# Attention inside an encoder layer: column sums taken for four key tiles at a time, over eight probability tiles, and the second w_ada stream taken in half the space

## Chip, cores and metric

The kernel runs on 8 cores of one Trainium2 chip. The metric is the device time of one launch in microseconds, taken on the slowest core. Each core works on one of four sequences and owns one half of its positions (2048 of 4096); cores do not exchange data.

## What is computed

One bidirectional encoder layer, width 1024, 4 sequences of 4096 positions. The parts that matter here:

```python
mod = silu(c) @ w_ada + b_ada                  # 6 x 1024 columns: sh1 sc1 g1 sh2 sc2 g2
h = rmsnorm(x) * (1 + sc1) + sh1
q, k, v, z, xbc, dt = split(h @ w_in)          # 4 heads, each with two maps of width 64
p = softmax(q k^T / 8)                         # per head two maps p1, p2 over 4096 keys
a = p1 - lam * p2                              # differential attention
o = rmsnorm(a @ v, subln_w) * (1 - lam_init)   # per head, width 128
x = x + g1 * (concat(o, ssm) @ w_out)          # ssm: a Mamba-2 branch, computed before attention
h = rmsnorm(x) * (1 + sc2) + sh2
x = x + g2 * conv_glu_ffn(h)                   # 2816 wide, then a final rmsnorm
```

## The kernel before

Five stages follow each other: `front` (projections, rope), `ssd` (the Mamba-2 scan), `attention`, `oproj` (output projection, residual and second norm) and `ffn`. The instruction order of every engine is written out by hand; semaphores (`Sig`) tie the engines together, and `s.at(i)` is the value after event i.

**Attention.** The 2048 own queries are split into 4 groups of 512; with 4 heads that makes 16 units `u`. A unit walks over 32 key tiles of 128 keys; `n = 32*u + kt` numbers the steps. In step n TensorE first makes the scores of step n+2 (`s_mm`, line 1662: two matmuls of 64 rows, one for each map, 512 queries each, which run side by side), then adds the product of V and the probabilities of step n into two PSUM banks (`pv_mm`, line 1701: two matmuls of 128x128, one after the other). ScalarE turns the scores of a step, 128x1024 in two banks, into bf16 probabilities in one of `NPT` tiles `PT` (line 1749, Exp). There are two pairs of score banks, so the scores of step n+2 need the Exp of step n. The softmax denominators are sums over keys: a matmul with a block of ones of 128x32 puts them into 32 partitions of a third bank. Before the change four such matmuls (two key tiles x two maps, in four column groups of the array, line 1709) follow every second step; they run side by side, and partitions 32k hold partial sums that `dve_recip` adds. A fourth bank takes `pe_ms` (line 1645, three matmuls of the same 32-column form, placed behind step 27 of a unit), which sums squares for the norm of the unit before.

**Per unit, around the matmuls.** When a unit has ended, VectorE copies its banks (`dve_copy`, lines 1794, 1795, 1798). SyncE's queue (SP) carries the row statistics through DRAM to lay them out again: sums out and in (`sp_sums`: dsum to esum, esum to t), reciprocals out and back as a broadcast to 128 partitions (`sp_recip`: rr to erec, erec to r, 512 KB), mean squares (`sp_ms`: dsum to ems, ems to m) and the norm factors (`sp_rstd`: rs to ers, ers to rsb, 256 KB). VectorE uses them in `dve_recip`, `dve_mix` (which combines the two maps and squares, ending in `sqs` at line 1826) and `dve_att`. `pe_ms(u-1)` waits for `sqs` of unit u-1. SP issues in this order for a unit: `sp_sums(u)`, `sp_rstd(u-1)`, `sp_recip(u)`, `sp_ada` twice, `sp_ms(u)`.

**The second w_ada stream.** Columns 2048 to 6143 of `w_ada` are multiplied by silu(c) on VectorE and accumulated into `adas` [128, 4096] during units 0 to 7. Before: 16 loads of [128, 8, 256] (1 MB each, rows of 1 KB) into two buffers `wab`, each used by 8 instructions of 256 columns (line 1772); two loads per unit. The first two are issued before unit 0 ends.

**oproj.** The kernel adds tiles of x to the projected mix. Four x tiles (`xt`) lie in the space of `wab`, and all four are loaded in unit 8. The statistics of the last unit run inside `oproj`: `sp_prog` begins with `sp_recip(15)`, then per tile t a load of x tile t+4 (opx) and a store of the sum (x1s), and behind t = 6 `sp_ms(15)`. VectorE takes tiles 0, 1, 2, then the first part of the last mix, and goes on in turns. TensorE does eight tiles and then waits for `ms_cp(15)` and for the diagonal matrices `dg` of `ln_pe(0)` (line 158), which VectorE makes behind `last_ms`.

Of the kernel before, what the change touches and what calls it, by code (L numbers as in the profile page):

```python
# [6 lines left out]
F32 = mybir.dt.float32; BF16 = mybir.dt.bfloat16; I32 = mybir.dt.int32  # L7
# [1481 lines left out]
def attention(c):  # L1489


    nc, m = c.nc, c.m
    pe, act, dve, pool, sp = c.pe, c.act, c.dve, c.pool, c.sp
    pb, ps, attT = c.pb, c.ps, c.attT
    kT = m.sb("kT", [128, 4, T], BF16); qT = m.sb("qT", [128, 4, NOWN], BF16); vA = m.sb("vA", [128, 32, 512], BF16)
    qTh = m.sb("qTh", [128, 4], BF16); qB = m.sb("qB", [128, 4, 2], BF16)
    NPT = 4
    woutb = c.woutb = m.top("woutb", [128, 8, D], BF16)
    o1s = [m.top(f"o1{i}", [128, 512], F32) for i in range(2)]; c.off_o1 = m.hi; o2 = m.top("o2", [128, 512], F32); dsum = m.top("dsum", [128, 512], F32)
    r12 = m.top("r12", [128, 2, 512], F32); c.off_r12 = m.hi; rsb = m.top("rsb", [128, 512], F32)  # L1500
# [28 lines left out]
    c.xt = [nc.alloc_sbuf_tensor_at(f"opx{i}", [128, D], F32, offset=c.off_wab + 4 * D * i) for i in range(4)]  # L1529
# [8 lines left out]
    def bank(role, u):  # L1538
        return pb[4 + (role - u) % 4]
# [34 lines left out]
        sp.dma_start(out=rsb[:], in_=c.ers_d[u:u + 1, :].to_broadcast([128, 512])).then_inc(rs_in.s, 16)  # L1574

    def sp_ada(i):
        if i >= 16:
            return
        if i >= 2:
            sp.wait_ge(ada_s.s, ada_s.at(8 * (i - 2) + 7))  # L1580
        sp.dma_start(out=wab[i % 2][:], in_=wav[:, :, 2048 + i * 256:2048 + (i + 1) * 256]).then_inc(w_in[i % 2].s, 16)

    def sp_prog():
        for s in c.kv_done:
            sp.wait_ge(s.s, s.base)

        sp.wait_ge(c.yo_mm.s, c.yo_mm.at(31))
        sp.wait_ge(c.ssd_mm.s, c.ssd_mm.at(c.ssd_last))
        kv = c.kT_d.rearrange("(h p) t -> p h t", p=128); qv = c.q_d.rearrange("(h p) t -> p h t", p=128)
        vv = c.v_d.rearrange("(t p) e -> p t e", p=128)  # L1590
        sp.dma_start(out=qT[:, :, 0:512], in_=qv[:, :, 0:512]).then_inc(q_in[0].s, 16)
        sp.dma_start(out=kT[:, 0, :], in_=kv[:, 0, :]).then_inc(k_in[0].s, 16)
        for i in range(4):
            if i > 0:
                sp.wait_ge(v_in[i - 1].s, v_in[i - 1].at(0))
            sp.dma_start(out=vA[:, i * 8:(i + 1) * 8, :], in_=vv[:, i * 8:(i + 1) * 8, :]).then_inc(v_in[i].s, 16)
        for h in range(1, 4):
            sp.dma_start(out=kT[:, h, :], in_=kv[:, h, :]).then_inc(k_in[h].s, 16)
        sp.dma_start(out=qT[:, :, 512:NOWN], in_=qv[:, :, 512:NOWN]).then_inc(q_in[1].s, 16)
        for h in range(4):  # L1600
            sp.dma_start(out=qTh[:, h:h + 1], in_=c.qh_d[h * 128:(h + 1) * 128, :]).then_inc(qh_in.s, 16)
        sp.wait_ge(c.yo_mm.s, c.yo_mm.at(32))
        sp_ada(0); sp_ada(1)
        sp.wait_ge(ad_z.s, ad_z.at(0))
        sp.dma_start(out=adas[0:1, :].rearrange("p (a n) -> p a n", a=4), in_=c.bada_d[:, 2 * D:6 * D].rearrange("p (a n) -> p a n", a=4)).then_inc(b_in.s, 16)
        for u in range(NU):
            sp_sums(u)
            if u > 0:
                sp_rstd(u - 1)
# [38 lines left out]
    def pe_prog():  # L1648
# [42 lines left out]
        def pv_mm(n):  # L1691
            u, kt = divmod(n, 32)
            h = units[u][1]; i = n
            if kt == 0 and u > 1:
                pe.wait_ge(ms_cp.s, ms_cp.at(u - 2))
            if u == 0 and kt % 8 == 0:
                pe.wait_ge(v_in[kt // 8].s, v_in[kt // 8].at(0))
            for sub in range(2):
                if kt == 0 and u > 0 and sub == 1:
                    pe.wait_ge(o_cp.s, o_cp.at(3 * u - 3))  # L1700
                ins = pe.matmul(bank(sub, u)[:, :], lhsT=vA[:, kt, h * 128:(h + 1) * 128], rhs=PT[i % NPT][:, sub * 512:(sub + 1) * 512], start=kt == 0, stop=kt == 31)  # L1701
            if kt == 31:
# [59 lines left out]

    def dve_ada(i):

        dve.wait_ge(w_in[i % 2].s, w_in[i % 2].at(i // 2))
        cols = adas[:, i * 256:(i + 1) * 256]
        if i == 0:
            dve.wait_ge(b_in.s, b_in.at(0))
        for kc in range(8):
            if kc > 0:  # L1770
                dve.wait_ge(ada_s.s, ada_s.at(8 * i + kc - 1))
            dve.scalar_tensor_tensor(out=cols, in0=wab[i % 2][:, kc, :], scalar=c.cact[:, kc:kc + 1], in1=cols, op0=ALU.mult,  # L1772
                                     op1=ALU.add).then_inc(ada_s.s, 1)
# [12 lines left out]
    def dve_copy(u):  # L1786
# [59 lines left out]
    def dve_prog():  # L1846
        for u in range(NU):
# [42 lines left out]
def oproj(c):  # L1890
# [550 lines left out]
```

## Time and profile before

| | us |
|---|---|
| median of 3 runs (1791.58 to 1798.35) | 1792.25 |
| the profiled execution, its own time | 1790.94 |
| its span on core 3, the slowest | 1789.7 |
| TensorE busy in that span | 1621.7 (91%) |
| ScalarE busy | 1047.7 (59%) |
| VectorE busy | 898.8 (50%) |
| attention, from the first scores to the last (core 3) | 638.5 to 1179.2 |

The profile is one execution, shown for the slowest core. Shares over the whole span mix stages with different limits; attention must be read from stretches inside it. Start times are microseconds from the first instruction. Rows that TensorE's matmuls give are pipelined: a duration is longer than the time until the next can start, so times are taken from start to start.

### The profile page before, as it was taken

The page shows a single profiled execution, that of the slowest core. Times are in us where ns is not written, and L with a number is a line of the kernel's source. Part 1 is how long each engine was busy: PE and PEld are TensorE (multiplying, and loading weights), DVE is VectorE, ACT ScalarE, POOL GpSimd, SP SyncE. Part 2 cuts the span into 40 slices and gives each one's busy share as a digit, 9 for nine tenths or more (in the row PEclk, how much of TensorE's full clock was granted, in tenths as well). Part 3 has the DMA queues.
Part 4 walks back from the last instruction along what each step waited for, and adds up shares of the span by engine and source line. Part 5 has one row for each costly group of instructions (what it writes and reads, how often), then busy time and mean ns, then how long its engine had stood idle before and what let it go on. Part 6 is the DMA issues. An engine that isn't in the chain of part 4 may idle for free.

```text
span 1789.7 us, 26752 instructions; the slowest of 8 cores (1772.7 to 1789.7 us)
## 1 busy us (share of the span) xinstructions
PE 1621.7 (91%) x9443; PEld 704.4 (39%) x9443; DVE 898.8 (50%) x1404; ACT 1047.7 (59%) x1419; POOL 163.5 (9%) x178
## 2 busy tenths in 40 slices
PE   4799899897777679999999999997899999999998
PEld 1466555443333312222223322244554444444443
DVE  1234467757887814445542232255545554456544
ACT  0345577544654579999998899952344541354511
POOL 0000010011111100000000000000023320022200
PEclk8799999999998989999999999998999999999999
DMA  9945255132000076342311100136369992387722
GB/s 238 195 140 191 59 58 67 36 93 54 10 24 25 24 245 146 84 113 67 104 47 65 39 21 19 38 76 179 124 100 107 113 105 94 106 81 73 71 71 94
DMA packets 191203, 160.87 MB, mean 90 GB/s; under 512 B 119154, under 2 KB 166898, under 8 KB 190563
## 3 DMA queue, kind: packets, MB, share of 16 engines
q0 software_dynamic: 118608, 40.92, 21.0%
q1 hardware_dynamic: 68308, 114.04, 20.6%
q10 hardware_dynamic: 4160, 4.19, 0.9%
q8 instruction: 82, 1.34, 0.3%
q14 instruction: 45, 0.37, 0.1%
HBM read 171.92 MB, written 28.12 MB: 112 GB/s over the span
## 4 chain that ended last, share of the span: by engine, by line
PE 79%; DVE 7%; ACT 4%; issue 4%; DMA 3%; SPq 1%; POOL 0%; DVEq 0%; ACTq 0%; POOLq 0%
PE ps L1701 15%; PE ps L1662 9%; PE ps L2226 9%; PE ps L2207 9%; PE ps L2215 8%; PE ps L158 5%; PE ps L1709 5%; PE ps L453 4%; PE ps L1034 3%; DMA wabh<-w_ada 2%; PE ps L1979 2%; PE ps L431 2%; PE ps L415 1%; PE ps L1027 1%; PE ps L1187 1%
## 5 line engine op out<-in xcount | busy, mean ns | idle before, releaser
L1749 ACT ACTIVATE PT<-ps 128x1024 bf16<-128x1024 f32 x512 | 499.5, 1020 | 37.6 <-PE ps L1662 14.9
L1701 PE MATMUL ps<-PT,vA 128*128 128x512 bf16 x1024 | 313.1, 385 | 1.5
L1662 PE MATMUL ps<-qT,kT 64*128 64x512 bf16 x1024 | 200.6, 389 | 5.8 <-DVE y L1448 4.4
L2207 PE MATMUL ps<-h2T,wgb 128*128 128x512 bf16 (+1 forms) x880 | 163.3, 336 | 1.9 <-DVEq L65 1.1
L2226 PE MATMUL ps<-wfob,actT 128*128 128x512 bf16 x704 | 153.8, 382 | 7.5 <-DVE actT L2277 7.5
L2215 PE MATMUL ps<-h2T,wub 128*128 128x512 bf16 x704 | 159.1, 379 | 0.0
L1662 PEld LDWEIGHTS ps<-qT,kT 64*128 64x128 bf16 x1024 | 49.1, 93 | 173.3 <-issue 173.3
L2247 ACT ACTIVATE facc<-facc 128x1024 f32<-128x1024 f32 x44 | 46.5, 1057 | 116.5 <-DVE facc L2266 116.5
L2207 PEld LDWEIGHTS ps<-h2T,wgb 128*128 128x128 bf16 x880 | 76.1, 97 | 91.2 <-issue 4.1
L2226 PEld LDWEIGHTS ps<-wfob,actT 128*128 128x128 bf16 x704 | 69.1, 98 | 92.1 <-issue 10.5
L1701 PEld LDWEIGHTS ps<-PT,vA 128*128 128x128 bf16 x1024 | 59.7, 97 | 114.9 <-issue 114.9
L1709 PE MATMUL ps<-PT,ones_b 128*32 128x512 bf16 x1024 | 102.4, 390 | 0.0
L2215 PEld LDWEIGHTS ps<-h2T,wub 128*128 128x128 bf16 x704 | 67.0, 98 | 78.1 <-issue 0.4
L2253 ACT ACTIVATE fraw<-ot 128x1024 f32<-128x1024 f32 x16 | 16.9, 1058 | 132.5 <-DVE ot L2288 132.5
L2277 DVE TENSOR_TENSOR actT<-ps,facc 128x512 bf16<-128x512 f32 x88 | 56.7, 686 | 45.6 <-ACT facc L2247 45.6
L2240 ACT ACTIVATE fraw<-ps 128x512 f32<-128x512 f32 (+1 forms) x110 | 53.2, 506 | 41.2 <-PE ps L2207 41.2
L2264 DVE SCALAR_TENSOR_TENSOR facc<-fraw,pc,facc 128x1024 f32<-128x1024 f32 x44 | 56.4, 1281 | 39.3 <-ACT facc L2245 39.3
L1034 PE MATMUL ps<-hTw,wA 128*128 128x512 bf16 x256 | 65.5, 408 | 7.5 <-DVEq L65 7.5
L1709 PEld LDWEIGHTS ps<-PT,ones_b 128*32 128x32 bf16 x1024 | 26.2, 92 | 109.0 <-issue 109.0
L1772 DVE SCALAR_TENSOR_TENSOR adas<-wab,cact,adas 128x256 f32<-128x256 f32 x128 | 61.8, 483 | 11.7
L1830 DVE COPY dsum<-ps 96x512 f32<-96x512 f32 x16 | 11.0, 686 | 112.9 <-PE ps L1645 112.9
L2168 POOL DMA_DIRECT2D wgb<-w_ffn_in x42 | 37.1, 884 | 293.3 <-PE ps L2215 282.7
(339 smaller groups left out, 2347.9 us busy)
## 6 DMA issues: line engine op xcount, KB each, us to landing
wab<-w_ada SPq DMA_DIRECT2D x18, 1024.0 KB, 9.9
xt<-x SPq DMA_DIRECT2D x32, 512.0 KB, 7.7
wgb<-w_ffn_in POOLq DMA_DIRECT2D x44, 256.0 KB, 4.7
wub<-w_ffn_in POOLq DMA_DIRECT2D x44, 256.0 KB, 5.8
r<-erec SPq DMA_DIRECT2D x16, 512.0 KB, 4.2
opx<-x SPq DMA_DIRECT2D x16, 512.0 KB, 7.3
x1s<-x1t SPq DMA_DIRECT2D x16, 512.0 KB, 8.9
xr<-x1s SPq DMA_DIRECT2D x16, 512.0 KB, 3.2
```

The source lines that it names most:

```text
L158: ins = pe.matmul(c.pb[n.banks[kc % 4]][:, i * 128:(i + 1) * 128], lhsT=src(4 * gi + i)[:, kc * 128:(kc + 1) * 128], rhs=n.dg[(4 * gi + i) ...
L453: ins = pe.matmul(bank(k)[:, 0:c1 - c0], lhsT=wxb[u % 3][:, kc, :], rhs=src[:, kc, c0:c1], start=kc == 0, stop=kc == 7)
L1034: ins = pe.matmul(b[:, :], lhsT=wA[:, kc, ch * 128:(ch + 1) * 128], rhs=hTw[:, kc, g * 512:(g + 1) * 512], start=kc == 0, stop=kc == 7)
L1662: ins = pe.matmul(pb[2 * (n % 2) + sub][:, :], lhsT=kT[prt, h, kt * 128:(kt + 1) * 128], rhs=qT[prt, h, qg * 512:(qg + 1) * 512], start=Tr ...
L1701: ins = pe.matmul(bank(sub, u)[:, :], lhsT=vA[:, kt, h * 128:(h + 1) * 128], rhs=PT[i % NPT][:, sub * 512:(sub + 1) * 512], start=kt == 0, ...
L1709: ins = pe.matmul(bank(2, u)[32 * k:32 * k + 32, :], lhsT=ones_b[:, 0:32], rhs=src, start=kt == 1, stop=kt == 31)
L1749: act.activation(out=PT[n % NPT][:], in_=ps[:, b:b + 1024], func=AF.Exp, scale=0.125)._wait_ge(sc_ok.s, sc_ok.at(n)).then_inc(pt_ok.s, 1)
L1772: dve.scalar_tensor_tensor(out=cols, in0=wab[i % 2][:, kc, :], scalar=c.cact[:, kc:kc + 1], in1=cols, op0=ALU.mult, op1=ALU.add).then_inc( ...
L2207: ins = pe.matmul(pb[k % 2][:, 0:r1 - r0], lhsT=wgb[wj][:, kc, :], rhs=h2T[:, kc, t0 - 1 + r0:t0 - 1 + r1], start=kc == 0, stop=kc == 7)
L2215: ins = pe.matmul(pb[2 + ug][:, :], lhsT=wub[wj][:, kc, :], rhs=h2T[:, kc, t0 + ug * 512:t0 + (ug + 1) * 512], start=kc == 0, stop=kc == 7)
L2226: ins = pe.matmul(pb[4 + hf + 2 * (t % 2)][:, :], lhsT=actT[:, j, ti * 128:(ti + 1) * 128], rhs=wfob[:, j, hf * 512:(hf + 1) * 512], start ...
L2277: dve.tensor_tensor(out=actT[:, j, ug * 512:(ug + 1) * 512], in0=pb[2 + ug][:, :], in1=acc[aj][:, ug * 512:(ug + 1) * 512], op=ALU.mult)._ ...
```

## The change

It does two things. (1) The sums over keys are taken every fourth step instead of every second, eight matmuls in a row instead of four, with `NPT` = 8 probability tiles (8 KB more per partition). ScalarE's wait for a free tile is then for a group of four. (2) To make the room, `wab` becomes two tiles of [128, 1024] (8 KB instead of 16 KB per partition): 32 loads of 512 KB with rows of 4 KB, one VectorE instruction of 1024 columns for each. Four loads per unit: two are issued ahead of `sp_recip(u)`, two behind it. VectorE takes two of its four instructions of a unit ahead of `dve_recip`, one behind it and one in the middle of `dve_mix`. Only two x tiles now fit where `wab` was; x tiles 2 and 3 go to the space of `kT`/`qT`, and are loaded at the start of SP's program of `oproj`, ahead of `sp_recip(15)`, once the last scores are done.

```diff
-    NPT = 4
+    NPT = 8
-    wab = [m.sb(f"wab{i}", [128, 8, 256], F32) for i in range(2)]
+    wab = [m.sb(f"wab{i}", [128, 1024], F32) for i in range(2)]
 def sp_ada(i):
-        if i >= 16:
+        if i >= 32:
             return
         if i >= 2:
-            sp.wait_ge(ada_s.s, ada_s.at(8 * (i - 2) + 7))
-        sp.dma_start(out=wab[i % 2][:], in_=wav[:, :, 2048 + i * 256:2048 + (i + 1) * 256]).then_inc(w_in[i % 2].s, 16)
+            sp.wait_ge(ada_s.s, ada_s.at(i - 2))
+        kc, cb = i % 8, i // 8
+        sp.dma_start(out=wab[i % 2][:], in_=c.wada_d[kc * 128:(kc + 1) * 128, 2048 + cb * 1024:2048 + (cb + 1) * 1024]).then_inc(w_in[i % 2].s, 16)
 # sp_prog, unit u
+            sp_ada(4 * u + 2)
+            sp_ada(4 * u + 3)
             sp_recip(u)
-            sp_ada(2 * u + 2)
-            sp_ada(2 * u + 3)
+            sp_ada(4 * u + 4)
+            sp_ada(4 * u + 5)
             sp_ms(u)
             if u == 8:
-                sp.wait_ge(ada_s.s, ada_s.at(127))
-                for t in range(4):
+                sp.wait_ge(ada_s.s, ada_s.at(31))
+                for t in range(2):
 # pv_mm
-            if kt % 2 == 1:
-                if kt == 1 and u > 0:
+            if kt % 4 == 3:
+                if kt == 3 and u > 0:
                     pe.wait_ge(o_cp.s, o_cp.at(3 * u - 2))
-                for k in range(4):
-                    src = PT[(i - 1 + k // 2) % NPT][:, (k % 2) * 512:(k % 2 + 1) * 512]
-                    ins = pe.matmul(bank(2, u)[32 * k:32 * k + 32, :], lhsT=ones_b[:, 0:32], rhs=src, start=kt == 1, stop=kt == 31)
+                for k in range(8):
+                    g = k % 4
+                    src = PT[(i - 3 + k // 2) % NPT][:, (k % 2) * 512:(k % 2 + 1) * 512]
+                    ins = pe.matmul(bank(2, u)[32 * g:32 * g + 32, :], lhsT=ones_b[:, 0:32], rhs=src, start=kt == 3 and k < 4, stop=kt == 31 and k >= 4)
 # act_prog
-            if n >= NPT and n % 2 == 0:
-                act.wait_ge(pv_rd.s, pv_rd.at((n - NPT) // 2))
+            if n >= NPT and n % 4 == 0:
+                act.wait_ge(pv_rd.s, pv_rd.at((n - NPT) // 4))
 # dve_ada: one instruction of 1024 columns instead of eight of 256
+        dve.scalar_tensor_tensor(out=cols, in0=wab[i % 2][:], scalar=c.cact[:, kc:kc + 1], in1=cols, op0=ALU.mult, op1=ALU.add).then_inc(ada_s.s, 1)
 # dve_prog, unit u < 8
-                dve_ada(2 * u)
+                dve_ada(4 * u)
+                dve_ada(4 * u + 1)
             dve_recip(u)
-                dve_ada(2 * u + 1)
+                dve_ada(4 * u + 2)
             for k in range(4):
                 dve_mix(u, k)
+                if u < 8 and k == 1:
+                    dve_ada(4 * u + 3)
 # oproj, sp_prog
+        sp.wait_ge(c.sc_ok.s, c.sc_ok.at(c.pt_last))
+        for t in (2, 3):
+            sp.dma_start(out=xt[t][:], in_=c.x_d[t * 128:(t + 1) * 128, :]).then_inc(x_in[t].s, 16)
         c.last_recip_io()
```

## Rows read from the trace of the kernel before

**Rows 1.** The profile's page: head and TensorE's share.
```profile
span 1789.7 us, 26752 instructions; the slowest of 8 cores (1772.7 to 1789.7 us)
...
PE 1621.7 (91%) x9443; PEld 704.4 (39%) x9443; DVE 898.8 (50%) x1404; ACT 1047.7 (59%) x1419; POOL 163.5 (9%) x178
```

**Rows 2.** The list of cores: span and mean granted clock.
```profile
core 7: 1789.3 us, clock 0.964
```

**Rows 3.** Stretch 840 to 880: busy by engine, clock, DMA share, GB/s.
```profile
840.00:880.00 40.00, 39.79 (x238) 10.16 (x237) 20.89 (x45) 37.52 (x41) 0.00 (x0) 1.00 0.24 75
```

**Rows 4.** The chain that ended last, inside 641 to 1182 alone.
```profile
by line: PE ps L1701 51.1%; PE ps L1662 30.5%; PE ps L1709 15.6%; PE ps L1673 0.8%; PE ps L1685 0.8%; PE ps L1645 0.6%; issue 0.3%; PE ps L1687 0.2%; PE ps L1987 0.1%; PE ps L1275 0.0%; PE ps L1729 0.0%
```

**Rows 5.** TensorE in order of time: start, us, what; end of unit 2.
```profile
769.07 0.40 PE L1709 MATMUL ps<-PT,ones_b 128*32 128x512 bf16 x4
769.40 0.39 PE L1662 MATMUL ps<-qT,kT 64*128 64x512 bf16 x2
769.72 0.61 PE L1701 MATMUL ps<-PT,vA 128*128 128x512 bf16 x2
770.26 0.39 PE L1662 MATMUL ps<-qT,kT 64*128 64x512 bf16 x2
...
771.12 0.40 PE L1709 MATMUL ps<-PT,ones_b 128*32 128x512 bf16 x4
771.35 0.39 PE L1645 MATMUL ps<-sqs,ones_b 128*32 128x512 bf16 x3
771.66 0.39 PE L1662 MATMUL ps<-qT,kT 64*128 64x512 bf16 x2
...
776.09 0.87 PE L1701 MATMUL ps<-PT,vA 128*128 128x512 bf16 x2
776.89 0.39 PE L1662 MATMUL ps<-qT,kT 64*128 64x512 bf16 x2
```

**Rows 6.** Exp and scores in order of time; idle before and its releaser last.
```profile
639.66 1.00 ACT L1749 ACTIVATE PT<-ps 128x1024 bf16<-128x1024 f32 x1
...
640.91 0.61 PE L1662 MATMUL ps<-qT,kT 64*128 64x512 bf16 x2 [1.35 <-ACT PT L1749]
...
740.87 1.94 ACT L1749 ACTIVATE PT<-ps 128x1024 bf16<-128x1024 f32 x2
...
744.80 0.39 PE L1662 MATMUL ps<-qT,kT 64*128 64x512 bf16 x2
...
745.23 1.94 ACT L1749 ACTIVATE PT<-ps 128x1024 bf16<-128x1024 f32 x2 [0.17 <-PE ps L1662]
```

**Rows 7.** Statistics of unit 1: SP's issues, then VectorE.
```profile
716.85 0.32 SPq L1553 DMA_DIRECT2D erec<-rr  x1
721.73 0.34 SPq L1557 DMA_DIRECT2D r<-erec  x1
...
726.97 0.69 DVE L1816 TENSOR_TENSOR o<-o,r 128x512 f32<-128x512 f32 x1 [4.71 <-DMA r<-erec]
...
738.50 0.69 DVE L1830 COPY dsum<-ps 96x512 f32<-96x512 f32 x1 [6.41 <-PE ps L1645]
```

**Rows 8.** The same copy behind pe_ms for units 0 and 2.
```profile
705.29 0.69 DVE L1830 COPY dsum<-ps 96x512 f32<-96x512 f32 x1 [0.67 <-PE ps L1645]
...
771.78 0.69 DVE L1830 COPY dsum<-ps 96x512 f32<-96x512 f32 x1 [4.67 <-PE ps L1645]
```

**Rows 9.** A VectorE group of 1024 columns, and the stretch 1209 to 1226.
```profile
L2264 DVE SCALAR_TENSOR_TENSOR facc<-fraw,pc,facc 128x1024 f32<-128x1024 f32 x44 | 56.4, 1281 | 39.3 <-ACT facc L2245 39.3
...
1209.00:1226.00 17.00, 9.74 (x46) 4.07 (x44) 11.56 (x16) 4.60 (x8) 0.00 (x0) 0.91 1.14 327
```

**Rows 10.** The start of oproj: SP, VectorE, TensorE.
```profile
1218.67 1.17 SPq L1562 DMA_DIRECT2D ems<-dsum  x3
...
1228.91 0.16 DVE L1836 TENSOR_TENSOR rs<-m 32x16 f32<-32x16 f32 x1 [7.66 <-DMA m<-ems]
...
1230.41 10.31 PE L158 MATMUL ps<-dg,x1t 128*128 128x128 f32 x64 [11.15 <-DVE dg L146]
```

More of the change, by code:

```diff
@@ L1494, in attention @@
     pb, ps, attT = c.pb, c.ps, c.attT
-    kT = m.sb("kT", [128, 4, T], BF16); qT = m.sb("qT", [128, 4, NOWN], BF16); vA = m.sb("vA", [128, 32, 512], BF16)
+    c.off_kT = m.lo; kT = m.sb("kT", [128, 4, T], BF16); qT = m.sb("qT", [128, 4, NOWN], BF16); vA = m.sb("vA", [128, 32, 512], BF16)
     qTh = m.sb("qTh", [128, 4], BF16); qB = m.sb("qB", [128, 4, 2], BF16)
-    NPT = 4
+    NPT = 8
     woutb = c.woutb = m.top("woutb", [128, 8, D], BF16)
@@ L1505, in attention @@
     c.off_wab = m.lo
-    wab = [m.sb(f"wab{i}", [128, 8, 256], F32) for i in range(2)]
+    wab = [m.sb(f"wab{i}", [128, 1024], F32) for i in range(2)]
     oh = m.sb("oh", [128, 16], F32); ah = m.sb("ah", [128, 4], F32); sqh = m.sb("sqh", [128, 4], F32); rsh = m.sb("rsh", [128, 4], F32)
     ones_b = m.top("ones_b", [128, 128], BF16)
-    wav = c.wada_d.rearrange("(kc p) n -> p kc n", p=128)
     adas = c.adas
@@ L1528, in attention @@
     c.wo_in = Sig(nc, "wout_in", 16)
-    c.xt = [nc.alloc_sbuf_tensor_at(f"opx{i}", [128, D], F32, offset=c.off_wab + 4 * D * i) for i in range(4)]
+    c.xt = [nc.alloc_sbuf_tensor_at(f"opx{i}", [128, D], F32, offset=(c.off_wab if i < 2 else c.off_kT + 4 * D + 16 * NQ - 8 * D) + 4 * D * i) for i in range(4)]
     c.x_in = [dsig(f"opx_in{i}") for i in range(4)]
@@ L1763, in dve_ada @@
     def dve_ada(i):
+        kc, cb = i % 8, i // 8
         dve.wait_ge(w_in[i % 2].s, w_in[i % 2].at(i // 2))
-        cols = adas[:, i * 256:(i + 1) * 256]
+        cols = adas[:, cb * 1024:(cb + 1) * 1024]
         if i == 0:
             dve.wait_ge(b_in.s, b_in.at(0))
[L1769 to L1773, printed above, removed]
+        else:
+            dve.wait_ge(ada_s.s, ada_s.at(i - 1))
+        dve.scalar_tensor_tensor(out=cols, in0=wab[i % 2][:], scalar=c.cact[:, kc:kc + 1], in1=cols, op0=ALU.mult, op1=ALU.add).then_inc(ada_s.s, 1)
     def dve_halo():
@@ L1797, in dve_copy @@
             dve.wait_ge(ms_out.s, ms_out.at(3 * u - 1))
-        dve.tensor_copy(out=dsum[:], in_=bank(2, u)[:, :])._wait_ge(pv_rd.s, pv_rd.at(16 * u + 15)).then_inc(o_cp.s, 1)
+        dve.tensor_copy(out=dsum[:], in_=bank(2, u)[:, :])._wait_ge(pv_rd.s, pv_rd.at(8 * u + 7)).then_inc(o_cp.s, 1)
     def dve_recip(u):
@@ L1882, in attention @@
     c.at_ok, c.o_cp, c.ada_s, c.pv_rd, c.ah_ok, c.ms_cp, c.sum_in, c.pt_ok, c.sq_ok, c.pt_last = at_ok, o_cp, ada_s, pv_rd, h_cp, ms_cp, sum_in, pt_ok, sq_ok, N - 1
-    c.NU = NU
-    c.old = old + c.older + [s.close(n) for s, n in ((init, 1), (attz, 1), (sc_ok, N), (h_z, 1), (h_q, 2), (h_s, 1), (h_p, 1), (pv_o, NU), (ad_z, 1), (h_pv, 1), (h_sq, 1), (h_ms, 1), (h_me, 1), (h_ln, 1), (h_rs, 1))]
-    c.old16 = old16 + [s.close(n) for s, n in [(x, 1) for x in k_in + v_in + q_in] + [(qh_in, 4), (b_in, 1)] + [(x, 8) for x in w_in]] + c.kv_done
+    c.NU = NU; c.sc_ok = sc_ok
+    c.old = old + c.older + [s.close(n) for s, n in ((init, 1), (attz, 1), (h_z, 1), (h_q, 2), (h_s, 1), (h_p, 1), (pv_o, NU), (ad_z, 1), (h_pv, 1), (h_sq, 1), (h_ms, 1), (h_me, 1), (h_ln, 1), (h_rs, 1))]
+    c.old16 = old16 + [s.close(n) for s, n in [(x, 1) for x in k_in + v_in + q_in] + [(qh_in, 4), (b_in, 1)] + [(x, 16) for x in w_in]] + c.kv_done
 def oproj(c):
@@ L1896, in oproj @@
     xt = c.xt
+    assert m.lo == c.off_kT + 4 * D + 16 * NQ + 16 * (NQ % 2), (m.lo, c.off_kT)
+    m.sb("opx_place", [128, 2 * D], F32)
     hsts = m.sb("hsts", [1, 4], F32); t8 = m.sb("t8", [128, 8], F32)
@@ L1989, in pe_prog @@
     def pe_prog():
-        pe.wait_ge(c.ada_s.s, c.ada_s.at(127))
+        pe.wait_ge(c.ada_s.s, c.ada_s.at(31))
         pe.wait_ge(c.ms_cp.s, c.ms_cp.at(c.NU - 2))
```

## The prediction

> **What bounds the kernel now.** I read the page first: TensorE is busy for 91% of a span of 1789.7 us [rows 1]. That is an average, so the next view is a stretch inside attention. In 40 us TensorE is busy for 39.79, ScalarE for 37.52 and VectorE for 20.89, at the full granted clock of 1.00 [rows 3]. The chain of waits inside 641 to 1182 says the same: 97% of it is matmuls of three lines (V products 51.1%, scores 30.5%, column sums 15.6%), and ScalarE does not appear [rows 4]. So attention is bound by TensorE, with ScalarE close behind, and whatever the change takes from TensorE's loop comes off the end, until ScalarE or a wait takes over.
>
> Then the order of time. Two steps take 771.12 - 769.07 = 2.05 us [rows 5]: column sums 0.33, then twice scores 0.32 and V products 0.54. Line 1709's four matmuls run side by side and each streams 512 columns, as do the two of line 1662; the V pair runs one after the other, so one stream costs 0.54 - 0.32 = 0.22 us, and about 0.11 us is left over in each of the five groups. That 0.11 is paid wherever the form of the matmul changes (32 columns, 64 rows, 128x128).
>
> **Part 1, eight sums in a row.** Per four steps the streams stay the same and one change of form out of ten goes. The trace has this very case: at step 27 a second round of 32-column matmuls stands behind the first, starting 771.35 - 771.12 = 0.23 later, and the next scores start at 771.66, so both rounds take 0.54 against 2 x 0.33 apart [rows 5]. Saved: 0.12, or 0.11 by the streams; I take 0.11 of 4.10, in 8 x 16 = 128 groups: 14.1 us. Bounds: 0 if the second round cost a full 0.33, and 15.4 at 0.12.
>
> The Trainium skill (TensorEngine Tiling, Key Properties) says that a change of tiling mode drains the engine, while another tile of the same mode does not. By that rule too one drain in ten goes, and the left-over of 0.11 us per group agrees with it.
>
> ScalarE must now be followed step by step, as the sums are bunched. An Exp starts 745.23 - 744.80 = 0.43 after its scores start, when it waits for them; back to back it follows the one before by 1.94 - 1.02 = 0.92 and lasts 1.02; and the scores that wait for an Exp start 640.91 - 640.66 = 0.25 after its end [rows 6]. Put the first scores behind the sums at 0: the others can start at 0.86, 1.72 and 2.58, and the next four at 3.99. The first Exp starts at 0.43 and ends at 1.45, so the scores at 1.72 may go from 1.70 on. The second starts at 1.35, ends at 2.37 and frees the scores at 2.62, not 2.58: TensorE waits 0.04. The third ends at 3.29 and is early enough. So four steps take 4.03, and 0.07 is kept. The 0.25 comes from one wait at a low clock; with 0.20 or less nothing is lost, with 0.30 about 0.09 per four steps. In the two units with halo work the steps are longer and the 0.11 is kept.
>
> The boundary gains as well. The first V product of a unit waits for the copy of the bank before: the pair lasts until the next scores 776.89 - 776.09 = 0.80 instead of 0.54 [rows 5], a stall of 0.26 in each of 15 boundaries. The last group of sums stands between the end of the V products and this wait, and is 0.21 longer now; that 0.21 hides in the stall, so it doesn't have to be paid: 15 x 0.21 = 3.2 us. ScalarE's wait for a free tile of PT is for sums that ended four steps ago: nothing.
>
> Sum for TensorE: 14 units x 8 x 0.07 = 7.8, two halo units x 8 x 0.11 = 1.8, boundaries 3.2: 12.8, rounded to 13 since the 0.07 is a rounded 0.075. Ends: 7 (0.09 lost of each 0.11) and 18 (nothing lost).
>
> **Part 2, the w_ada stream.** VectorE's instructions grow from 256 to 1024 columns; the nearest row is 1281 ns [rows 9], so 32 of them are 41 us. VectorE has room [rows 3], so this by itself is worth nothing. What counts is the chain of statistics that `pe_ms` waits for, since a TensorE queue that waits there stops everything. Its spare time is the idle time ahead of the copy at line 1830, less 0.43 us from `pe_ms` to that copy (771.35 to 771.78) [rows 5, 8] and some 0.15 of signalling: 5.8 us in unit 1 [rows 7], 4.1 in unit 2 and 0.1 in unit 0 [rows 8].
>
> What is moved into it: SP issues two loads (1.05 MB) between rsb and erec. In unit 1 erec is issued at 716.85 and r, which waits for erec's completion, at 721.73, and the mix starts at 726.97 [rows 7]: erec already sits behind the broadcast rsb in SP's queue, and it will now sit behind 1.05 MB more. At 327 GB/s, the rate of a stretch with full DMA engines [rows 9], that is 3.2 us. SP's own issuing hides under it. One VectorE instruction in the middle of the mix adds 1.28. TensorE arrives about 0.8 earlier. What may come back is that r is followed by 0.5 MB instead of 2.1 MB; I take 0 to 1 us for it. Shift against the spare time: 4.3 to 5.3 us. Unit 1 holds, unit 2 is short by 0.2 to 1.2, the rest of units 3 to 7 hold; for all of them 0.5 us. Unit 0 has no spare time, but the two loads in front of its sums are 1.05 MB shorter in all, which gives 3.2 back: short by 1 to 2, I take 1.3. Ends for part 2: 0, and 9 (three more us on every one of the later units of core 3 that have the least).
>
> The Trainium skill (DMA: Bandwidth & Descriptors, Queues, rings and completion order) says that on each DMA engine descriptors are consumed in ring order; by that rule erec does wait for both loads. Its fit of 2.0 us plus bytes over 436 GB/s would be an estimate of 4.4 us for 1.05 MB from rest, and 2.4 without the fixed part; the sum goes by the row.
>
> **Part 3, x tiles 2 and 3.** In unit 8 two loads fewer, hidden before and now. In `oproj` the same 1.05 MB now goes ahead of the last `sp_recip`, and so of all that follows it in the queue. There the queue matters: `ems` is issued at 1218.67, TensorE has idled 11.15 us when it starts at 1230.41, and VectorE waited 7.66 of that for m from ems [rows 10]. From 1209 to 1226 the DMA engines are full (share 1.14) [rows 9], so work put in ahead comes out at the end: 1.05 MB at 327 GB/s is 3.2 us, less what fits into the quiet time around erec; I take 2.7. Ends 0 and 4. VectorE's use of x tile 2 comes later than its landing.
>
> **Sum.** -13 + 0.5 + 1.3 + 2.7 = -8.5. The profiled execution took 1790.94 (span 1789.7 [rows 1]), 1.3 below the median. 1792.25 - 8.5 = 1783.7; I say 1783.5. Core 7 is as slow as core 3 [rows 2], so both must gain; the loop is the same on both. Less than 0.5% (9 us) is within what a measurement of this kernel can tell from no change, and the forecast lies at that edge.
>
> **Rivals.**
> - A, the loop keeps all: the 0.04 wait isn't there and the loads hide in the quiet time. -18 + 0 + 0 + 1 gives 1775. For it: ScalarE has no share in the chain of attention [rows 4]. Against it: the arithmetic of the Exps leaves no slack. Chance 0.22.
> - B, the sums give nothing: the second round reloads the four column groups and costs a full 0.33, or ScalarE's hand-over is longer than 0.30. Then 0 to -3 for the loop, -3 boundary, +4.5: 1791. Against it stands the pair at 771.12 and 771.35 [rows 5]. Chance 0.10.
> - C, the statistics become the bound: if two loads delay erec by 6 instead of 3.2 us, the shift is 8 and units 1 to 7 fall short by 2 to 4 each [rows 7, 8], some 20 us, and unit 0 by 4: -13 + 24 + 3 = +14, 1806. It decides from a delay of about 5 us on; spare times of 4 to 6 us speak against it. Chance 0.06. A milder form, a total of 5 us of stalls more than I take, gives 1789: chance 0.16.
> - The forecast, 1779 to 1786: chance 0.46.
>
> **Range and chances.** 1774 to 1791 leaves out C and the outer parts of A and B. Faster by over 0.5% (below 1783.3): A and somewhat over half of the forecast, 0.50. Within 0.5%: the rest of it, B and the milder C, 0.44. Slower: 0.06.
>
> **What would show it.** After the change four steps between two groups of sums should take 4.03 us (4.10 before); a unit some 32.4 to 32.5 instead of 33.3; the groups of line 1709 eight matmuls in 0.54; idle time of TensorE ahead of line 1662 named ScalarE, some hundredths of a us at a time; the first V pair of a unit 0.59 instead of 0.80; the idle time at line 1830 down to 1 or 2 us in unit 1, and TensorE idle ahead of line 1645 in units 0 and 2; ems to m longer by 2.7. Wrong it would be if sums cost 0.66 per group, if the mean unit is below 32.2 (no hand-over wait), or if TensorE waits ahead of line 1645 in every unit.

## The result

| | before | after |
|---|---|---|
| median over 20 executions each | 1793.67 us | 1787.24 us |
| ratio | | 0.9968, 95% interval 0.9954 to 0.9982 |

The change makes the kernel 0.32% faster: 5.7 us, between 3.2 and 8.2. (The ratios compare fast runs alone; in slow runs the cores of one die take several per cent longer at a lower granted clock, and the medians of all executions, here and below, include them.) The forecast was 8.5 us of gain, 1783.5 of 1792.25, with a range of 1774 to 1791. The time lies in that range, but on the other side of the 0.5% line from where I had put the slightly larger chance, and 1.2 us above the band of 1779 to 1786 to which I had given 0.46.

The profiled execution of after took 1787.2 us. Its page, head, the share of each engine and two groups (line, operation, shapes, count, busy time and mean, idle time before it and its releaser):

```profile
span 1785.9 us, 26496 instructions; the slowest of 8 cores (1764.0 to 1785.9 us)
...
PE 1615.6 (90%) x9443; PEld 700.9 (39%) x9443; DVE 877.5 (49%) x1308; ACT 1034.3 (58%) x1419; POOL 163.3 (9%) x178
...
L1752 ACT ACTIVATE PT<-ps 128x1024 bf16<-128x1024 f32 x512 | 486.1, 1028 | 37.6 <-PE ps L1664 36.0
...
L1775 DVE SCALAR_TENSOR_TENSOR adas<-wab,cact,adas 128x1024 f32<-128x1024 f32 x32 | 41.0, 1283 | 41.3 <-DMA wab<-w_ada 40.5
```

Against [rows 1], TensorE has the same 9443 matmuls and 6 us less busy time. The w_ada instruction costs 1283 ns, as the 1281 of [rows 9]. VectorE idles another 41.3 us ahead of these instructions, 40.5 of it waiting for their loads.

**The loop.** TensorE in order of time around the end of unit 4 (the counterpart of [rows 5]):

```profile
805.18 0.61 PE L1712 MATMUL ps<-PT,ones_b 128*32 128x512 bf16 x8
805.62 0.39 PE L1647 MATMUL ps<-sqs,ones_b 128*32 128x512 bf16 x3
805.94 0.39 PE L1664 MATMUL ps<-qT,kT 64*128 64x512 bf16 x2
...
806.80 0.39 PE L1664 MATMUL ps<-qT,kT 64*128 64x512 bf16 x2
...
807.66 0.39 PE L1664 MATMUL ps<-qT,kT 64*128 64x512 bf16 x2
...
808.56 0.39 PE L1664 MATMUL ps<-qT,kT 64*128 64x512 bf16 x2
...
809.42 0.61 PE L1712 MATMUL ps<-PT,ones_b 128*32 128x512 bf16 x8
809.97 0.39 PE L1664 MATMUL ps<-qT,kT 64*128 64x512 bf16 x2
810.29 0.66 PE L1703 MATMUL ps<-PT,vA 128*128 128x512 bf16 x2
810.88 0.39 PE L1664 MATMUL ps<-qT,kT 64*128 64x512 bf16 x2
```

Eight sums take 809.97 - 809.42 = 0.55 us. From the scores at 805.94 the others follow at 0.86, 1.72, 2.62 and 4.03: the 0.04 us wait sits at the fourth scores, where the working of the Exps had put it, and four steps take 4.03 instead of 4.10. The first V pair of the next unit lasts 810.88 - 810.29 = 0.59 where it had been 0.80.

VectorE and ScalarE in the list of waits, 643 to 1172 (engine, line, releaser: us in total, times, longest), and below them the VectorE row of before, 641 to 1182:

```profile
DVE dsum L1832 <- PE ps L1647: 92.1, 15, 12.1
...
ACT PT L1752 <- PE ps L1664: 36.0, 116, 0.6
```
```profile
DVE dsum L1830 <- PE ps L1645: 112.9, 15, 12.7
```

TensorE has no entry for ScalarE there except one of 1.4 us at the very first steps, so the 0.04 us is read from start times alone; of the sign "idle time named ScalarE" the list shows nothing. VectorE's idle time ahead of the copy behind `pe_ms` has shrunk but it is still there in every unit from 0 to 14: the statistics came in time.

**Statistics of unit 4.** SP's queue, then VectorE (as [rows 7], three units later):

```profile
817.01 0.34 SPq L1573 DMA_DIRECT2D rsb<-ers  x1
817.44 0.86 SPq L1581 DMA_DIRECT2D wab<-w_ada  x2
818.39 0.38 SPq L1552 DMA_DIRECT2D erec<-rr  x1
824.84 0.33 SPq L1556 DMA_DIRECT2D r<-erec  x1
...
823.19 1.28 DVE L1775 SCALAR_TENSOR_TENSOR adas<-wab,cact,adas 128x1024 f32<-128x1024 f32 x1 [5.50 <-DMA wab<-w_ada]
...
829.47 0.69 DVE L1818 TENSOR_TENSOR o<-o,r 128x512 f32<-128x512 f32 x1 [4.34 <-DMA r<-erec]
...
838.51 0.69 DVE L1832 COPY dsum<-ps 96x512 f32<-96x512 f32 x1 [2.85 <-PE ps L1647]
```

From erec to r it is 6.45 us where it was 4.88, and 2.85 us of idle time are left at the copy. Over all cores and units 1 to 7 the medians are 6.4 against 3.0, and the chain from the copy of a unit's banks to the end of its `sqs` is 4.05 us longer (24.2 against 20.2).

**The start of oproj.** SP, VectorE, TensorE on core 0 (as [rows 10]):

```profile
1179.63 0.34 SPq L1573 DMA_DIRECT2D rsb<-ers  x1
1180.06 0.86 SPq L1949 DMA_DIRECT2D opx<-x  x2
1181.01 0.38 SPq L1552 DMA_DIRECT2D erec<-rr  x1
1187.36 0.33 SPq L1556 DMA_DIRECT2D r<-erec  x1
...
1212.16 0.91 SPq L1561 DMA_DIRECT2D ems<-dsum  x3
...
1224.54 0.16 DVE L1838 TENSOR_TENSOR rs<-m 32x16 f32<-32x16 f32 x1 [9.94 <-DMA m<-ems]
...
1226.04 9.68 PE L158 MATMUL ps<-dg,x1t 128*128 128x128 f32 x64 [13.42 <-DVE dg L146]
```

VectorE waits 9.94 us for m instead of 7.66, TensorE 13.42 instead of 11.15. r is issued 7.7 us behind rsb.

And a thing I had not looked for: TensorE's granted clock drops here, and for longer than before. Two rows of after, then the one of before in which it happens (start:end, length, busy time of PE, PEld, DVE, ACT, POOL, granted clock, DMA share, GB/s). In before the five microseconds on either side of it have a clock of 1.00:

```profile
1185.00:1190.00 5.00, 5.00 (x28) 3.90 (x28) 2.21 (x5) 1.15 (x2) 1.12 (x2) 0.65 0.42 107
1190.00:1195.00 5.00, 5.00 (x17) 1.87 (x16) 1.33 (x2) 0.00 (x0) 2.38 (x3) 0.67 0.90 231
```
```profile
1195.00:1200.00 5.00, 5.00 (x21) 2.38 (x21) 1.87 (x5) 0.58 (x2) 3.50 (x4) 0.66 0.88 155
```

**Where the time went.** One execution varies by some us from core to core, so I read the same marks on all eight cores of every profile and took medians. In us:

| | ratio to before (95%) | first to last scores | last scores to `ln_pe(0)` | TensorE idle ahead of it | issue of rsb to issue of r, oproj |
|---|---|---|---|---|---|
| before | | 540.9 | 49.9 | 9.9 | 3.6 |
| after | 0.9968 (0.9954 to 0.9982) | 527.7 | 54.8 | 12.9 | 7.8 |
| sums_by_two | 1.0016 (0.9997 to 1.0034) | 540.8 | 54.4 | 14.2 | 7.9 |
| w_half_only | 0.9995 (0.9973 to 1.0018) | 540.8 | 50.3 | 10.3 | 3.7 |
| x_early | 0.9931 (0.9901 to 0.996) | 527.7 | 50.7 | 9.1 | 3.6 |
| x_five_early | 0.9913 (0.9882 to 0.9944) | 527.6 | 49.7 | 7.8 | 3.7 |
| x_behind | 0.995 (0.9923 to 0.9978) | 527.7 | 53.0 | 11.1 | 3.9 |
| x_on_act | 0.994 (0.9908 to 0.9971) | 528.0 | 50.6 | 8.8 | 3.7 |
| w_behind | one run, 1783.19 us | 529.3 | 53.6 | 10.2 | not read |
| exp_short | one run, 1779.74 us | 523.6 | 53.4 | 11.1 | not read |

Attention gives 13.2 us, and the start of `oproj` takes 4.9 of them back. Outside these two stretches the profiles differ as well: in that of after the first scores start 4.0 us later, and from `ln_pe(0)` to the end it takes 1.3 us more (medians of 558.7 against 557.4). No instruction changed there, and the cores of one profile differ by 13 us or more in the first and by 4 to 5 in the second.

### The profile page after: what moved, and what is told of

Read it like the earlier page. It is cut to its first block, busy times and chain, and to the rows that moved or that the text cites. A ratio compares the mean times of both kernels' runs of the same rounds, so it can differ in the third digit from the quotient of the medians.

```text
span 1785.9 us, 26496 instructions; the slowest of 8 cores (1764.0 to 1785.9 us)
## 1 busy us (share of the span) xinstructions
PE 1615.6 (90%) x9443; PEld 700.9 (39%) x9443; DVE 877.5 (49%) x1308; ACT 1034.3 (58%) x1419; POOL 163.3 (9%) x178
## 4 chain that ended last, share of the span: by engine, by line
PE 79%; DVE 7%; ACT 4%; issue 4%; DMA 4%; SPq 1%; POOL 0%; DVEq 0%; another core or an unknown queue 0%; ACTq 0%; POOLq 0%
PE ps L1703 15%; PE ps L1664 10%; PE ps L2236 9%; PE ps L2217 9%; PE ps L2225 8%; PE ps L158 5%; PE ps L453 4%; PE ps L1712 4%; PE ps L1034 3%; DMA wabh<-w_ada 2%; PE ps L1989 2%; PE ps L431 2%; PE ps L415 1%; PE ps L1027 1%; DMA wA<-w_in 1%
## 5 line engine op out<-in xcount | busy, mean ns | idle before, releaser
L1752 ACT ACTIVATE PT<-ps 128x1024 bf16<-128x1024 f32 x512 | 486.1, 1028 | 37.6 <-PE ps L1664 36.0
L1712 PE MATMUL ps<-PT,ones_b 128*32 128x512 bf16 x1024 | 78.7, 384 | 0.0
L2274 DVE SCALAR_TENSOR_TENSOR facc<-fraw,pc,facc 128x1024 f32<-128x1024 f32 x44 | 56.4, 1281 | 39.3 <-ACT facc L2255 39.3
L158 PE MATMUL ps<-dg,xt 128*128 128x128 f32 x512 | 60.4, 280 | 1.8 <-DVE dg L146 1.8
L1775 DVE SCALAR_TENSOR_TENSOR adas<-wab,cact,adas 128x1024 f32<-128x1024 f32 x32 | 41.0, 1283 | 41.3 <-DMA wab<-w_ada 40.5
L453 PE MATMUL ps<-hTw,wxb 128*128 128x512 bf16 (+1 forms) x320 | 58.9, 339 | 2.3 <-ACT raw L599 2.3
```

The costliest lines, as they stand in the source:

```text
L158: ins = pe.matmul(c.pb[n.banks[kc % 4]][:, i * 128:(i + 1) * 128], lhsT=src(4 * gi + i)[:, kc * 128:(kc + 1) * 128], rhs=n.dg[(4 * gi + i) ...
L453: ins = pe.matmul(bank(k)[:, 0:c1 - c0], lhsT=wxb[u % 3][:, kc, :], rhs=src[:, kc, c0:c1], start=kc == 0, stop=kc == 7)
L1712: ins = pe.matmul(bank(2, u)[32 * g:32 * g + 32, :], lhsT=ones_b[:, 0:32], rhs=src, start=kt == 3 and k < 4, stop=kt == 31 and k >= 4)
L2274: dve.scalar_tensor_tensor(out=acc[aj][:], in0=raw[:, 0:1024], scalar=pc[:, FCW + 3 * j:FCW + 3 * j + 1], in1=acc[aj][:], op0=ALU.mult, op ...
```

## Experiments

The first four stand against a before of 1795.82 us, the others against 1796.76. All diffs are against the changed kernel and shortened to the lines that matter.

**sums_by_two**: sums every second step, all else as changed.

```diff
-            if kt % 4 == 3:
-                for k in range(8):
+            if kt % 2 == 1:
+                for k in range(4):
-            if n >= NPT and n % 4 == 0:
+            if n >= NPT and n % 2 == 0:
```

> The changed kernel with the column sums taken for two key tiles again, four matmuls every second step; eight probability tiles, the w_ada stream and the x tiles as changed. If the loop's gain is all that the column sums bring (13 us), a unit takes 33.3 us again, attention from the first to the last scores 540.7, and the time is the kernel before plus what the rest costs, 4 to 5 us: ratio 1.002 to 1.003. If instead part of the 13 us came from the w_ada stream (fewer VectorE instructions, fewer waits), a unit stays below 33.2.

1799.91 us, ratio 1.0016. A unit takes 33.28 us again, as before, and attention 540.8. TensorE and SP in order of time (core 2):

```profile
806.31 0.40 PE L1711 MATMUL ps<-PT,ones_b 128*32 128x512 bf16 x4
...
808.36 0.40 PE L1711 MATMUL ps<-PT,ones_b 128*32 128x512 bf16 x4
...
1191.88 0.34 SPq L1573 DMA_DIRECT2D rsb<-ers  x1
...
1200.98 0.33 SPq L1556 DMA_DIRECT2D r<-erec  x1
```

Two steps take 2.05 us. So the whole gain of attention is that of the sums, and eight tiles of PT alone give nothing. The start of `oproj` stays 4.5 us longer than before, so this much of the loss has nothing to do with the sums. (On the core shown r comes later than on most; the median from rsb to r is 7.9.)

**w_half_only**: sums by two, four tiles of PT, and room for all four x tiles beside the halved `wab`, loaded in unit 8. (The diff leaves out the lines that it shares with sums_by_two.)

```diff
-    NPT = 8
+    NPT = 4
+    m.sb("opx_room", [128, 2 * D], F32)
-                for t in range(2):
+                for t in range(4):
-        for t in (2, 3):
-            sp.dma_start(out=xt[t][:], in_=c.x_d[t * 128:(t + 1) * 128, :]).then_inc(x_in[t].s, 16)
```

> The kernel before with the new w_ada stream alone: two wab tiles of 1024 columns, 32 loads, two of four ahead of sp_recip; four probability tiles, sums for two key tiles, and four x tiles loaded in unit 8 as before. My theory: the chain of statistics is 3 to 5 us longer but inside its spare time, so a unit takes 33.3 us, the time from the last scores to ln_pe(0) is 50 us as before, and the ratio is 1.000. Rival: the stream costs time by itself (TensorE idle ahead of the squares' sums in unit 0, or memory traffic), ratio 1.002.

1796.16 us, ratio 0.9995, with an interval from 4.8 us faster to 3.2 slower: the new w_ada stream costs nothing that can be measured, and attention takes 540.8 as before. In the units, from the issue of rsb to that of r it is as long as in after (8.80 us in one of the slowest core; medians 8.5 and 7.8), but between the end of `sqs` and `pe_ms` 2 to 3 us stay free in units 1 to 7. In `oproj` r is issued 3.7 us behind rsb and `ln_pe(0)` comes at 50.3. Against sums_by_two, at the same sums, the two x tiles (with the room for eight tiles of PT) cost 54.4 - 50.3 = 4.1 us.

**x_early**: x tiles 2 and 3 loaded during unit 14, into the part of `kT` that is no longer read by then.

```diff
+            if u == 13:
+                sp.wait_ge(sc_ok.s, sc_ok.at(32 * 14 - 1))
+                for t in (2, 3):
+                    sp.dma_start(out=c.xpre[t][:], in_=c.x_d[t * 128:(t + 1) * 128, :]).then_inc(c.x_in[t % 4].s, 16)
-        for t in (2, 3):
-            sp.dma_start(out=xt[t][:], in_=c.x_d[t * 128:(t + 1) * 128, :]).then_inc(x_in[t].s, 16)
```

> The changed kernel, but x tiles 2 and 3 are loaded during unit 14, into the part of kT that units 0 to 13 of the walk have finished with, instead of at the start of oproj ahead of the last sp_recip. Theory Q (the 1.05 MB put ahead in SP's queue costs about 3 us of the 5 us that the time from the last scores to ln_pe(0) has grown by, median of the cores 50.0 before and 54.8 after): that time falls back to about 52 (50 if the clock's part goes as well), and the ratio to the kernel before is about 0.995 or less, against 0.9968. Theory K (all 5 us come from TensorE's clock and from chance): that time stays at 54 to 55 and the ratio at 0.997.

1780.46 us, ratio 0.9931: 12.4 us of gain, about twice that of the change. Start of `oproj` on core 6:

```profile
1172.39 0.34 SPq L1574 DMA_DIRECT2D rsb<-ers  x1
...
1178.12 0.34 SPq L1557 DMA_DIRECT2D r<-erec  x1
...
1214.33 10.22 PE L158 MATMUL ps<-dg,x1t 128*128 128x128 f32 x64 [8.93 <-DVE dg L146]
```

`ln_pe(0)` comes 4.1 us earlier than in after. The two differences, 54.8 - 50.7 here and 54.4 - 50.3 above, agree; in the pair of after and x_early nothing but the two loads differs. I had expected 52, or 50 if the clock's part went as well; the stretch is 50.7 though `pe_ms(15)` comes as late as in after.

**x_five_early**: tiles 2 to 6 taken in the same way, 2 to 4 in unit 14 and 5 and 6 in unit 15, and not in `oproj`.

```diff
+                for t in (2, 3, 4):          # in unit 14
+                for t in (5, 6):             # in unit 15
-            if t + 4 < 16:
+            if 6 < t + 4 < 16:
```

> As x_early, but x tiles 2 to 6 are loaded early (2 to 4 in unit 14, 5 and 6 in unit 15), so that SP's queue carries 1.6 MB less at the start of oproj than the kernel before. Theory Q: the wait of TensorE ahead of ln_pe(0), 11.2 us before and 13.4 after the change, falls to 6 to 8 us, and the ratio to the kernel before is 0.992 to 0.993. Theory K: the ratio is that of x_early.

1779.63 us, ratio 0.9913, the fastest of all; its interval overlaps that of x_early. TensorE's wait falls to 7.8 us and the stretch by another 1.0. Three loads less (1.5 MB) ahead of m bring 1.0 us. What the rest of the wait consists of, stores or the round trip itself, was not tested.

**x_behind**: the same loads in `oproj`, but behind `sp_recip(15)`. The bytes are the same, only the order differs.

```diff
+        c.last_recip_io()
         for t in (2, 3):
             sp.dma_start(out=xt[t][:], in_=c.x_d[t * 128:(t + 1) * 128, :]).then_inc(x_in[t].s, 16)
-        c.last_recip_io()
```

> The changed kernel with SP's loads of x tiles 2 and 3 moved behind sp_recip(15), still ahead of the loop over tiles. If the cost is the delay of the reciprocals (erec and r behind the two loads), the time from the last scores to ln_pe(0) falls from 54.8 (median of the cores) to about 51. If it is that 1.05 MB more pass through full DMA engines before ems, whose place in the queue doesn't change, it stays at 54 to 55, and the last reciprocals alone come some 3 us earlier. I expect the second, with a ratio near that of the changed kernel (0.997).

1782.96 us, ratio 0.995. SP's queue and TensorE:

```profile
1183.12 0.34 SPq L1573 DMA_DIRECT2D rsb<-ers  x1
...
1187.46 0.34 SPq L1556 DMA_DIRECT2D r<-erec  x1
1187.89 0.87 SPq L1950 DMA_DIRECT2D opx<-x  x2
...
1226.92 9.38 PE L158 MATMUL ps<-dg,x1t 128*128 128x128 f32 x64 [10.80 <-DVE dg L146]
```

In the median r goes out 3.9 us behind rsb, nearly as before the change, yet `ln_pe(0)` comes at 53.0. I had expected 54 to 55: my theory that the bytes alone count, wherever they stand, is wrong for some 1.8 of the 4.1 us. These are the price of the order.

The order does not act, on most cores, through VectorE waiting for r. VectorE on core 0 and on core 2 of after, first instruction of the last mix:

```profile
1196.23 0.68 DVE L1818 TENSOR_TENSOR o<-o,r 128x512 f32<-128x512 f32 x1
```
```profile
1198.34 0.69 DVE L1818 TENSOR_TENSOR o<-o,r 128x512 f32<-128x512 f32 x1 [6.43 <-DMA r<-erec]
```

Five cores find r there, as core 0; three wait, 0.2, 1.3 and 6.4 us (in before and in x_behind none does). In the medians of after and x_behind alike the mix starts 25.5 us behind the last scores, `pe_ms(15)` comes at 37.9 and ems is issued at 41.4. The kernels part behind that: from the issue of ems to the use of m it takes 12.0 us in after, 10.2 in x_behind, 8.2 in x_early and 9.0 in before (13.4 in sums_by_two against 9.4 in w_half_only). SP waits for erec's completion before it issues r and all that follows, so a late erec pushes the broadcast r and the load of x tile 4 some 3 to 4 us closer to ems. That this is how the order costs its 1.8 us is my reading; no run separates it. The other 2.3 are the two loads themselves, in a time in which the DMA engines are filling.

The Trainium skill (DMA: Bandwidth & Descriptors, Queues, rings and completion order) states that descriptors are consumed in ring order, and that a DMA's semaphore increment lands only behind all earlier writes of that DMA engine. By that rule erec's completion, for which SP waits, comes behind both loads; the 7.8 us from rsb to r against 3.9 agree.

**x_on_act**: the same loads on ScalarE's queue, directly behind the last scores.

```diff
-        sp.wait_ge(c.sc_ok.s, c.sc_ok.at(c.pt_last))
-        for t in (2, 3):
-            sp.dma_start(out=xt[t][:], in_=c.x_d[t * 128:(t + 1) * 128, :]).then_inc(x_in[t].s, 16)
+        act.wait_ge(c.sc_ok.s, c.sc_ok.at(c.pt_last))
+        for t in (2, 3):
+            act.dma_start(out=xt[t][:], in_=c.x_d[t * 128:(t + 1) * 128, :]).then_inc(x_in[t].s, 16)
```

> The changed kernel with the loads of x tiles 2 and 3 issued by ScalarE, at the start of its part of oproj, so not in SP's queue but at the same time and through the same DMA engines. If order within SP's queue is what costs, the time from the last scores to ln_pe(0) falls to 51 or less; if the bytes through full engines cost, it falls only by what moves into the quiet time before erec (they are issued some 6 us earlier than by SP), 1 to 3 us. I expect 52 to 53.

1786.72 us, ratio 0.994. ScalarE's queue (core 1):

```profile
1166.78 0.35 ACTq L2042 DMA_DIRECT2D opx<-x  x1
...
1167.16 0.45 ACTq L2042 DMA_DIRECT2D opx<-x  x1
```

r goes out 3.7 us behind rsb and `ln_pe(0)` comes at 50.6, as with x_early, where I had expected 52 to 53. The loads are issued 0.5 us behind the last scores against 9.3 in after, where they stand in SP's queue behind waits for the statistics. They are also on another queue, and no run changes the queue alone; but x_early, on SP's own queue and earlier still, gives the same 50.7, so I take the time of the issue to be the cause. So the 2.3 us of bytes are no fixed price either; they are the price of issuing late. The timed ratio, with its wide interval, does not tell this kernel from x_behind; the reading rests on the marks in the traces.

**w_behind**: in the units, the two w_ada loads ahead of `sp_recip(u)` go behind it.

```diff
+            sp_recip(u)
             sp_ada(4 * u + 2)
             sp_ada(4 * u + 3)
-            sp_recip(u)
```

> The changed kernel with all four w_ada loads of a unit issued behind sp_recip. The prediction's price of two loads ahead of erec is 3.2 us in the chain of statistics. Then the spare time ahead of the squares' sums in units 1 to 7 grows from about 3 us (median over cores) by 2 to 3 us, part of the gain going back as r is followed by loads again; a unit still takes 32.45 us, since spare time was left. If the spare time doesn't grow, the loads cost the chain nothing and the longer chain comes from the VectorE instruction in the mix alone (1.3 us).

1783.19 us in one run. r goes out earlier by 3.8 us (9.4 instead of 13.3 behind the copy of the sums, medians of units 1 to 7), but `sqs` is ready only 0.5 us earlier. VectorE's queue on core 1 shows why:

```profile
825.17 1.29 DVE L1775 SCALAR_TENSOR_TENSOR adas<-wab,cact,adas 128x1024 f32<-128x1024 f32 x1 [9.37 <-DMA wab<-w_ada]
...
827.03 0.68 DVE L1818 TENSOR_TENSOR o<-o,r 128x512 f32<-128x512 f32 x1
```

The w_ada instruction that stands ahead of the mix now waits for a load that comes behind r, and the mix with it. I had expected 2 to 3 us more spare time and got about 0.5. In unit 0 TensorE stalled ahead of `pe_ms` on most cores, up to 4 us; attention is 1.7 us longer than in after. By this one run the order that the change has chosen is the better one.

**exp_short**: Exp over 960 of 1024 columns; the other 64 columns of each PT tile are set to ones once, ahead of attention. Everything else is unchanged.

```diff
-            act.activation(out=PT[n % NPT][:], in_=ps[:, b:b + 1024], ...)
+            act.activation(out=PT[n % NPT][:, 0:960], in_=ps[:, b:b + 960], ...)
```

> The changed kernel with every Exp of a step taking 960 of its 1024 columns (the last 64 columns of the second map's probabilities are ones instead). TensorE's work is the same. A unit of the changed kernel takes 32.45 us, 0.28 more than nine groups of matmuls and their changes of form would need. If that is TensorE waiting for ScalarE's hand-over (my theory: 0.04 per four steps), Exps that end 0.07 and 0.12 us earlier take the wait away and a unit takes 32.15 to 32.2. If it is the second round of sums that costs more than 0.22 us, a unit stays at 32.45.

1779.74 us in one run. TensorE, steps 28 to 31 of a unit (core 7):

```profile
802.72 0.39 PE L1667 MATMUL ps<-qT,kT 64*128 64x512 bf16 x2
...
805.30 0.39 PE L1667 MATMUL ps<-qT,kT 64*128 64x512 bf16 x2
...
806.70 0.39 PE L1667 MATMUL ps<-qT,kT 64*128 64x512 bf16 x2
```

Four steps take 3.98 us: 3 x 0.86 + 1.40. The wait of 0.04 at the fourth scores is gone, a unit takes 32.15 and attention is another 4.1 us shorter. So the missing 0.04 of each group was indeed ScalarE's, as the working with a hand-over of 0.25 us had it.

## Why the prediction was right, and where it wasn't

**Part 1, the loop: right.** 13 us were forecast and 13.2 measured. The unit of 32.4 to 32.5 is 32.45, the eight sums take 0.54 to 0.55, the wait of 0.04 lies at the scores where it was put, and the first V pair lasts 0.59. sums_by_two takes all of it away and exp_short shows what limits it. Rivals A (no hand-over wait) and B (no gain from sums) both fall.

**Part 2, statistics: too dear.** 1.8 us of stalls were forecast. One core of eight stalled, for 1.2 us in unit 0; the median core did not, and units 2 and 1 had 1.8 and 3.4 us to spare there where a shortfall and about 1 were expected. The shift itself was sized about rightly: 4.3 to 5.3 us with TensorE's earlier arrival, where the chain is 4.05 longer and the spare time of units 1 to 7 fell by some 5, from 6.8 to 9.0 down to 1.8 to 3.6 (from the end of `sqs` to `pe_ms`, medians of the cores). What was wrong is the cover: I took the spare times of core 3, which are among the smallest of the eight, for those of the kernel. Unit 0 has 0.15 to 2.05 us left, and 0.15 is signalling alone, so it does sit at the edge. Rival C, shortfalls in units 1 to 7, does not come; where the statistics do hold TensorE up is the last unit, on core 2 of after.

**Part 3, x tiles: too cheap. This is the step that failed in size.** 2.7 us were forecast for 1.05 MB (3.2 at 327 GB/s less what the quiet time hides) with an end at 4. Measured are 4.1 by two pairs of kernels, so even the end was short. The working had put one cost there, bytes ahead of bytes. The runs show two: some 1.8 us because erec and what waits for it stand behind the loads (r issued 7.8 us behind rsb instead of 3.6), and 2.3 because the loads are issued late, when the engines are filling. I had the delay of erec in part 2, at the same place in the queue, and did not carry it over to the last unit, where ems follows in a full queue.

**Not in the working: the granted clock.** In all kernels with sums by four except exp_short, last scores to `pe_ms(15)` takes 37.9 us instead of 36.1 (in sums_by_two and w_half_only it is 36.1). The rows show the clock at its low level for some 6.8 us instead of 3.4, which accounts for about 1.7; on core 4 of after it does not fall there, and `pe_ms(15)` comes at 36.0. Most of this hides in TensorE's later wait: 54.8 against 54.4 in sums_by_two, and 50.7 in x_early against 50.3 in w_half_only, leave 0.4 for it. Another 0.4, the 50.3 of w_half_only against the 49.9 of before, has no cause that I can name and is small against the differences between cores.

**The sum.** By the marks: -13.2 in attention and +4.9 at the start of `oproj` (4.1 for the x tiles, 0.4 for the clock, 0.4 unnamed) make -8.3. That this is near the forecast of -8.5 is partly luck: the stalls were 1.8 too dear, and the x tiles 1.4 and what was not in the working 0.8 too cheap. The timed runs say -5.7, and -8.3 is at the edge of their interval. Chances of 0.50 for faster by over 0.5% and 0.44 for within it said that the forecast lay at that edge. Whether something real takes the other 2.6 us stays open. The stretch behind `ln_pe(0)` offers 1.3 of it (all the other eight kernels lie at 558.7 to 559.6 there, w_half_only among them, whose time is that of before), so before's single profile may have been a lucky one. Against a real loss stands x_early, with the same stretch behind `ln_pe(0)`: its marks give -12.4 and its timed runs 12.4 us of gain. For the other five timed kernels marks and times differ by 1 to 2 us, in either direction.

## What to carry to other kernels

Count the changes of form in a matmul loop and fold them. Then follow the engine that feeds the loop step by step: a bunched group can uncover a few hundredths of a microsecond per round. When a buffer is taken away, ask where its load goes. A megabyte put ahead of a small round trip holds up what the queue issues behind that round trip, and costs its own bytes as well: 4.1 us here where the bytes alone had been priced at 2.7. The same load issued nine microseconds earlier, or a unit earlier into space already free, cost next to nothing here (50.6 and 50.7 us against 50.3). And take the spare time of a chain from several cores, not from one.

## What the runs showed of the hardware

- A group of 32-column matmuls behind another needs no new change of form: eight in 0.54 to 0.55 us against 2 x 0.33; each change costs about 0.11.
- From the end of an Exp to the scores that wait for it: 0.25 us, seen once at a low clock before the change; the 0.04 us wait, found at full clock to the hundredth where that figure puts it, agrees with the same value there.
- With two loads of 512 KB ahead of a small DMA in SP's queue, the issue that waits for that DMA comes 4.2 us later (3.6 to 7.8 us behind rsb).
- Around 32 fp32 matmuls of one column each (`cols`), TensorE was granted its low level, 1.2 GHz, although the view shows it busy throughout. The clock falls during them, on core 0 of after near 1186.5, and four matmuls of 512 columns take 1.66 us instead of 0.86 behind them. With sums by two this lasts 3.4 us on every core, with sums by four mostly 6.8, in exp_short again mostly 3.4, and on a few cores it does not come at all. I can't say why:

```profile
1183.89 4.45 PE L2009 MATMUL ps<-cm,adas 128*128 128x1 f32 x32
1188.20 1.87 PE L1989 MATMUL ps<-woutb,attT 128*128 128x512 bf16 x4
1189.86 1.91 PE L1989 MATMUL ps<-woutb,ssmT 128*128 128x512 bf16 x4
...
1194.16 1.03 PE L1989 MATMUL ps<-woutb,attT 128*128 128x512 bf16 x4
1195.02 1.03 PE L1989 MATMUL ps<-woutb,ssmT 128*128 128x512 bf16 x4
```
